# Attention's first four query tiles in the order fourth, third, second, first

## The chip, the cores and the metric

The kernel runs on one core of a Trainium2 chip. The metric is the device time of one execution in microseconds; before the change the median of 3 runs is 1814.17 us (1810.67 to 1814.73).

The core has these engines: TensorE (PE, matrix multiply; PEld is its weight load), VectorE (DVE), ScalarE (ACT), GpSimd (POOL) and SyncE (SP). SP does no arithmetic in this kernel; it issues nearly all DMAs, one after the other in program order, and stops at a DMA whose semaphore has not come.

## The reference, cut to what matters

The program is one layer of a decoder, for a prompt of 1024 tokens and for 8 running sequences ("samples") of one new token each. Token mixing has four heads of differential attention and a pooling part; then follows a mixture of 64 experts.

```python
def diff_weights(logits, mask, lam):
    p = jax.nn.softmax(jnp.where(mask, logits, -jnp.inf), axis=-1)
    return p[0] - lam * p[1]

def one_block(args):                     # prompt: one block of 128 query rows
    qb, i = args
    q_pos = i * Q_BLOCK + jnp.arange(Q_BLOCK)
    causal = k_pos[None, :] <= q_pos[:, None]
    logits = jnp.einsum('bqhmd,bkhmd->mbhqk', qb, k).astype(jnp.float32) * scale
    wts = diff_weights(logits, causal, lam)
    return jnp.einsum('bhqk,bkhe->bqhe', wts.astype(v.dtype), v)

def diff_attn_sample(q, k, v, lam, k_past, v_past):   # samples: 2048 old keys and values each
    ...
    return (jnp.einsum('bhqk,bkhe->bqhe', wts[..., :n_past], v_past)
            + jnp.einsum('bhqk,bkhe->bqhe', wts[..., n_past:], v))
# per layer
    o = rmsnorm(attend(q, k, v, lam), lw['subln_g']) * (1.0 - lam_init)
    m = jnp.concatenate([o.reshape(*o.shape[:2], ATTN_W), pz], axis=-1) @ lw['w_out']
    x = x + g1[:, None, :] * rmsnorm(m, lw['post_mix_g'])
    h2 = modulate(rmsnorm(x, lw['pre_ffn_g']), sh2, sc2)
    x = x + g2[:, None, :] * rmsnorm(moe_ffn(h2, lw), lw['post_ffn_g'])
```

The mask is causal, so the block of query rows i needs only keys and values 0 to (i + 1) * 128. The blocks do not depend on each other.

## The kernel before, in words

The kernel is written out by hand: each engine has its own list of instructions in program order, and semaphores tie the lists together. It has three blocks with a barrier of all engines between them: projections with the key scores of the samples (to about 340 us), attention (about 342 to 730 us), and routing with the experts (the rest).

The change lies in the attention block. There a loop of 32 steps, s = 0 to 31, goes over 8 query tiles of 128 rows and 4 heads: tile i = s // 4, head k = s % 4. Per step:
- TensorE, `scores(s + 1)`: queries of the next step times the keys it may see (L1278) into PSUM, and the causal mask added by a matmul with the identity (L1282). It waits for the exponentials of step s.
- VectorE, `maxima` (L1453), and ScalarE, `exponentials` (L1089), for each of the two softmaxes; then VectorE's `combine` (L1462 to L1467) makes the weights.
- TensorE, `turn(s)`: transposes of the weights, one per 128 keys (L1308); ScalarE, `turned(s)`, copies them to SBUF (L1098); TensorE, `product(s)`: times the values (L1317); VectorE, `o_copy` (L1475).

The width of all of these is (i + 1) * 128 key columns. The rest of a tile's path (normalising the heads, the output projection L1339, two RMS norms, transposes, router logits) follows in fixed steps of the next three tiles and has the same size for every tile. `turn_o` (L1324) comes at the end of steps 4, 8, 12, ... and waits for the norm of the heads (L1110 on ScalarE, L1480 and L1482 on VectorE).

The same loop also does the samples' value product. The 128 pages of `cache_v` (256 KB each) go through a ring of 7 buffers `vring`. SP issues a page (L984) when the page seven before it has been used. TensorE multiplies 11 pages in each step from 3 to 13 and 7 in step 14 (L1295), in groups: up to four behind the scores, up to four behind the transposes, the rest behind the product. The page weights `wV` for them are made by VectorE in step 2 (L1538), out of an exponential on ScalarE (L1196, behind step 0). In steps 0 to 3 ScalarE and VectorE also split `w_out` into a rounded part `w_hi` (L1200) and a rest `w_lo` (L1613).

```python
V_RING, V_FIRST, V_STEP = 7, 3, 11
def pages_of(s):
    return range(max(0, (s - V_FIRST) * V_STEP), max(0, min(NS * NPG, (s - V_FIRST + 1) * V_STEP)))
# SP, load_values(p)
    if p >= V_RING:
        sp.wait_ge(v_used, p - V_RING + 1)
    sp.dma_start(vring[p % V_RING][:, :], vals).then_inc(v_in[p % V_RING], 16)
```

Of the kernel before, what the change touches and what calls it, by code (L numbers as in the profile page):

```python
# [13 lines left out]
ACT = mybir.ActivationFunctionType  # L14
# [3 lines left out]
P = 128  # L18
D = 1024
KC = D // P  # L20
# [6 lines left out]
NH = 4  # L27
# [7 lines left out]
NE = 64  # L35
# [134 lines left out]
def build(nc, ins, outs):  # L170
# [7 lines left out]
    with ctx:  # L178
# [24 lines left out]
        ps = ctx.enter_context(nc.psum_tensor("ps", [P, 8, 512], F32))  # L203
# [5 lines left out]
        qT_d = dram("qT_d", (NH, P, SEQ))  # L209
        mix_d = dram("mix_d", (NT + 1, P, KC, P))  # L210
        x1_d = dram("x1_d", (NTOK, D))
# [16 lines left out]
        def c(name, rows=P):  # L228
            a, b = at[name]
            return const[0:rows, a:b]  # L230

        ident = c("ident")
# [625 lines left out]
        NI = NT * NH  # L858
        V_RING, V_FIRST, V_STEP = 7, 3, 11
        W_STEPS = 4  # L860

        def pages_of(s):
            return range(max(0, (s - V_FIRST) * V_STEP), max(0, min(NS * NPG, (s - V_FIRST + 1) * V_STEP)))
# [82 lines left out]
        with nc.Block() as block:  # L946
            @block.sync
            def _(sp):
                def load_q(i):
                    if i >= 2:  # L950
                        sp.wait_ge(s_done[0], NH * (i - 1))
                        sp.wait_ge(s_done[1], NH * (i - 1))
                    sp.dma_start(q_h[i % 2][:, :, :], qT_d[:, :, i * P:(i + 1) * P].rearrange("h p t -> p h t")
                                 ).then_inc(q_in[i % 2], 16)

                def load_pooled(i):
                    if i:
                        sp.wait_ge(lo_pool, i)
                    sp.dma_start(mixp[:, :, :], mix_d[i + 1, :, NH:, :]).then_inc(mixp_in, 16)

                def load_x(i):
                    if i:
                        sp.wait_ge(t2_made, i)
                        sp.wait_ge(x1_out, 16 * i)
                    sp.dma_start(x1b[:, :], x_prompt[0][i * P:(i + 1) * P, :]).then_inc(x_in, 16)

                def store_x1(i):
                    sp.wait_ge(x1_made, i + 1)
                    sp.dma_start(x1_d[i * P:(i + 1) * P, :], x1b[:, :]).then_inc(x1_out, 16)

                def store_h2(i):
                    sp.wait_ge(h2_made, i + 1)
                    sp.dma_start(h2_d[i * P:(i + 1) * P, :], h2b[:, :]).then_inc(h2_out, 16)

                def store_h2T(i):
                    sp.wait_ge(h2T_here, 2 * i + 2)
                    sp.dma_start(h2T_d[i + 1].rearrange("p (k t) -> p k t", k=KC), h2T[:, :, :]).then_inc(h2T_out, 16)

                def load_values(p):
                    page = sp.value_load(tbl[0:1, p:p + 1], min_val=0, max_val=cache_v.shape[1] - 1)  # L980
# [100 lines left out]
            @block.scalar  # L1081
            def _(act):
                def exponentials(s):
                    i = s // NH
                    for m in range(2):
                        act.wait_ge(nmax_here[m], s + 1)
                        if s >= 2:
                            act.wait_ge(wt_tr, s - 1)
                        act.activation(ex2[s % 2][m][:, 0:(i + 1) * P],  # L1089
                                       ps[:, 2 * m:2 * m + 2, :].rearrange("p b t -> p (b t)")[:, 0:(i + 1) * P], ACT.Exp,  # L1090
                                       bias=s2[s % 4][:, m:m + 1], accum_out=s2[s % 4][:, 2 + m:3 + m]).then_inc(exp_done[m], 1)

                def turned(s):
                    i = s // NH
                    act.wait_ge(wt_tr, s + 1)
                    if s >= 2:
                        act.wait_ge(pv_done, s - 1)
                    act.activation(wtsT[s % 2][:, 0:i + 1, :], ps[:, 4:6, :].rearrange("p b (k t) -> p (b k) t", t=P)[:, 0:i + 1],  # L1098
                                   ACT.Copy).then_inc(wt_here, 1)
# [60 lines left out]

                def logits(i):
                    act.wait_ge(r_mm, i + 1)
                    act.activation(lg[:, i + 1, :], ps[:, 7, 0:NE], ACT.Copy).then_inc(lg_here, 1)

                def decoded(seq):
                    act.wait_ge(dec_mm, seq + 1)
# [98 lines left out]
            def _(pe):  # L1265
                def scores(s):
                    i, h = s // NH, s % NH
                    if h == 0:
                        pe.wait_ge(q_in[i % 2], 16 * (i // 2) + 16)
                    if s == NI // 2:  # L1270
                        pe.wait_ge(dec_here, NS)
                    for b in range(i // 4 + 1):
                        n = min(512, (i + 1) * P - 512 * b)
                        for m in range(2):
                            if b == 0 and s:
                                pe.wait_ge(exp_done[m], s)
                            d = slice(m * HD, m * HD + HD)
                            pe.matmul(ps[:, 2 * m + b, 0:n], q_h[i % 2][d, h, :], kT[d, h, 512 * b:512 * b + n],  # L1278
                                      start=True, stop=True)
                    c0 = (i % 4) * P  # L1280
                    for m in range(2):
                        pe.matmul(ps[:, 2 * m + i // 4, c0:c0 + P], ident, c("causal"), start=False, stop=True,  # L1282
                                  skip_group_check=True).then_inc(s_done[m], 1)

                def values(p):
# [14 lines left out]
                def turn(s):  # L1300
                    i = s // NH
                    pe.wait_ge(w_made, s + 1)
                    if s:
                        pe.wait_ge(wt_here, s)
                    if s % NH == 1 and i:
                        pe.wait_ge(lo_att, i)
                    for j in range(i + 1):
                        last = pe.transpose(ps[:, 4 + j // 4, (j % 4) * P:(j % 4 + 1) * P], ex2[s % 2][0][:, j * P:(j + 1) * P], ident)  # L1308
                    last.then_inc(wt_tr, 1)

                def product(s):
                    i, h = s // NH, s % NH
                    pe.wait_ge(wt_here, s + 1)
                    if s:
                        pe.wait_ge(o_here, s)
                    for j in range(i + 1):
                        last = pe.matmul(ps[:, 6, 0:P], wtsT[s % 2][:, j, :], v_all[:, j, h * P:(h + 1) * P],  # L1317
                                         start=(j == 0), stop=(j == i))
                    last.then_inc(pv_done, 1)

                def turn_o(i):
# [124 lines left out]
            def _(dve):  # L1446
                own = Own(dve, dve2)

                def maxima(s):
                    i = s // NH  # L1450
                    for m in range(2):
                        dve.wait_ge(s_done[m], s + 1)
                        dve.tensor_reduce(s2[s % 4][:, m:m + 1],  # L1453
                                          ps[:, 2 * m:2 * m + 2, :].rearrange("p b t -> p (b t)")[:, 0:(i + 1) * P], AX_X,
                                          ALU.max, negate=True).then_inc(nmax_here[m], 1)

                def combine(s):

                    st_, n = s2[s % 4], (s // NH + 1) * P
                    for m in range(2):  # L1460
                        dve.wait_ge(exp_done[m], s + 1)
                    own(dve.reciprocal(st_[:, 4:6], st_[:, 2:4]))  # L1462
# [1213 lines left out]
```

## Time and profile before

| | |
|---|---|
| median of 3 runs | 1814.17 us |
| the profiled execution | 1815.26 us |
| its span, first to last instruction | 1813.5 us |
| PE busy | 1677.9 us (93%) |
| PEld busy | 1208.5 us (67%) |
| DVE busy | 1132.3 us (62%) |
| ACT busy | 887.8 us (49%) |
| POOL busy | 655.3 us (36%) |
| mean granted TensorE clock | 0.966 of full speed |

The busy shares are means over very different stages. The experts (from about 840 us on) keep TensorE busy without a break; the attention block, where the change lies, has its own waits. So it is read by stretches: the table of stretches gives the busy time of each engine and the granted clock (1.00 is the level of 2.4 GHz, 0.50 that of 1.2 GHz) between two times, the timeline gives instructions in order of time with the idle time before them in brackets and what ended it, and the table by shape gives the duration of one instruction of each width. Ends of matmuls are modelled, so the start of the next instruction is the better measure.

### The profile page before, as it was taken

The page shows a single profiled execution, that of the slowest core. Times are in us where ns is not written, and L with a number is a line of the kernel's source. Part 1 is how long each engine was busy: PE and PEld are TensorE (multiplying, and loading weights), DVE is VectorE, ACT ScalarE, POOL GpSimd, SP SyncE. Part 2 cuts the span into 40 slices and gives each one's busy share as a digit, 9 for nine tenths or more (in the row PEclk, how much of TensorE's full clock was granted, in tenths as well). Part 3 has the DMA queues.
Part 4 walks back from the last instruction along what each step waited for, and adds up shares of the span by engine and source line. Part 5 has one row for each costly group of instructions (what it writes and reads, how often), then busy time and mean ns, then how long its engine had stood idle before and what let it go on. Part 6 is the DMA issues. An engine that isn't in the chain of part 4 may idle for free.

```text
span 1813.5 us, 25609 instructions
## 1 busy us (share of the span) xinstructions
PE 1677.9 (93%) x8473; PEld 1208.5 (67%) x8474; DVE 1132.3 (62%) x1511; ACT 887.8 (49%) x1325; POOL 655.3 (36%) x555
## 2 busy tenths in 40 slices
PE   5999999588987998687999999999999999999997
PEld 4555555333356667365888888888888888888853
DVE  3355675532235556665777777777777777777746
ACT  1111111232345554135676667667666767666633
POOL 0056676300000000103555555555555555555410
PEclk8999999699999999788999999999999999999999
DMA  9588866767762113746989889999899999998874
GB/s 343 203 281 279 275 206 211 253 210 226 238 226 70 59 53 154 257 158 245 302 289 309 300 296 311 299 308 311 286 306 316 299 308 301 301 319 289 276 224 191
DMA packets 151909, 457.38 MB, mean 252 GB/s; under 512 B 29592, under 2 KB 39794, under 8 KB 126169
## 3 DMA queue, kind: packets, MB, share of 16 engines
q1 hardware_dynamic: 111097, 368.08, 55.3%
q0 software_dynamic: 30720, 69.83, 16.9%
q10 hardware_dynamic: 9960, 17.83, 2.9%
q8 instruction: 68, 1.11, 0.2%
q14 instruction: 64, 0.52, 0.1%
HBM read 403.40 MB, written 86.54 MB: 270 GB/s over the span
## 4 chain that ended last, share of the span: by engine, by line
PE 55%; DVE 2%; DMA 1%; ACT 1%; issue 1%; ACTq 0%; POOLq 0%; DVEq 0%
PE ps L2227 29%; PE ps L2244 14%; PE ps L2213 5%; PE ps L2532 2%; PE ps L1885 1%; PE ps L2251 1%; PE ps L2550 1%; PE ps L1856 1%; DMA acc_d<-y 1%; DMA xg<-h_d,tokb 1%; PE ps L1840 0%; DVE sums L1941 0%; DVE pairs L1908 0%; DVE a L2585 0%; DVE gsc L1911 0%
## 5 line engine op out<-in xcount | busy, mean ns | idle before, releaser
L2227 PE MATMUL ps<-hi_gu,xT_hi 128*128 128x512 f32 x768 | 309.8, 403 | 0.0
L2272 DVE TENSOR_TENSOR lo_gu<-raw_gu,hi_gu 128x1024 fp32r<-128x1024 f32 x256 | 304.2, 1219 | 4.5
L2227 PE MATMUL ps<-hi_gu,xT_lo 128*128 128x512 f32 x768 | 301.1, 392 | 0.0
L2227 PE MATMUL ps<-lo_gu,xT_hi 128*128 128x512 f32 x768 | 299.4, 390 | 0.0
L2166 ACT ACTIVATE hi_gu<-raw_gu 128x1024 fp32r<-128x1024 f32 x256 | 260.7, 1064 | 0.0
L2106 POOL DMA_INDIRECT xg<-h_d,tokb x96 | 102.4, 1066 | 395.5 <-PE ps L2213 345.7
L2125 POOL DMA_INDIRECT acc_d<-yb,tokb x96 | 227.9, 2373 | 43.7 <-ACT yb L2180 24.9
L602 PE MATMUL ps<-w_in_sb,hT 128*128 128x512 f32 x512 | 223.7, 594 | 1.1 <-ACT hT L466 1.1
L446 POOL TENSOR_TENSOR prod<-kring,qbc 128x512 f32<-128x512 f32 x128 | 158.8, 1270 | 176.1 <-DMA kring<-in_cache_k 120.2
L602 PEld LDWEIGHTS ps<-w_in_sb,hT 128*128 128x128 f32 x512 | 95.9, 190 | 117.6 <-issue 116.3
L2180 ACT ACTIVATE yb<-ps,wslot 128x1024 f32<-128x1024 f32 x96 | 106.9, 1114 | 137.5 <-PE ps L2244 137.5
L2227 PEld LDWEIGHTS ps<-hi_gu,xT_lo 128*128 128x128 f32 x768 | 144.5, 188 | 32.3
L2227 PEld LDWEIGHTS ps<-lo_gu,xT_hi 128*128 128x128 f32 x768 | 145.2, 189 | 28.0
L2227 PEld LDWEIGHTS ps<-hi_gu,xT_hi 128*128 128x128 f32 x768 | 145.3, 189 | 26.6
L2276 DVE TENSOR_TENSOR xT_lo<-ps,xT_hi 128x1024 fp32r<-128x1024 f32 x96 | 117.5, 1224 | 61.4 <-ACT xT_hi L2172 61.4
L2272 DVE TENSOR_TENSOR lo_dn<-raw_dn,hi_dn 128x1024 fp32r<-128x1024 f32 x128 | 153.4, 1219 | 2.3
L2244 PE MATMUL ps<-hi_dn,hT_hi 128*128 128x512 f32 x384 | 149.5, 389 | 1.7 <-DVE hT_lo L2297 1.7
L2244 PE MATMUL ps<-hi_dn,hT_lo 128*128 128x512 f32 x384 | 150.4, 392 | 0.0
L2244 PE MATMUL ps<-lo_dn,hT_hi 128*128 128x512 f32 x384 | 149.4, 389 | 0.0
L756 DVE TENSOR_REDUCE sc<-prod 128x8 f32<-128x512 f32 x128 | 86.5, 684 | 85.9 <-POOL prod L446 84.9
L2297 DVE TENSOR_TENSOR hT_lo<-ps,hT_hi 128x256 fp32r<-128x256 f32 x96 | 40.7, 424 | 149.5 <-ACT hT_hi L2203 149.5
L2166 ACT ACTIVATE hi_dn<-raw_dn 128x1024 fp32r<-128x1024 f32 x128 | 132.3, 1064 | 0.0
(343 smaller groups left out, 2609.9 us busy)
## 6 DMA issues: line engine op xcount, KB each, us to landing
raw_gu<-in_expert_w_gate SPq DMA_DIRECT2D x64, 1024.0 KB, 8.4
raw_gu<-in_expert_w_up SPq DMA_DIRECT2D x64, 1024.0 KB, 11.7
raw_dn<-in_expert_w_down SPq DMA_DIRECT2D x64, 1024.0 KB, 7.2
kring<-in_cache_k SPq DMA_DIRECT2D x128, 256.0 KB, 3.1
vring<-in_cache_v SPq DMA_DIRECT2D x128, 256.0 KB, 3.1
adaw<-in_ada_w ACTq DMA_DIRECT2D x7, 2048.0 KB, 12.4
adaw<-in_ada_w SPq DMA_DIRECT2D x5, 2048.0 KB, 15.1
w_in_sb<-in_w_in SPq DMA_DIRECT2D x4, 2048.0 KB, 20.4
```

What stands on the lines that cost most here:

```text
L446: pool.tensor_tensor(prod[g % 2][:, :], kring[g % 4][:, :], qbc[n % 2][:, :], ALU.mult).then_inc(prod_made, 1)
L602: m = pe.matmul(ps[:, bank, :], hT[:, k, :], w_in_sb[:, k, col * AW:(col + 1) * AW], start=(k == 0), stop=(k == KC - 1))
L756: dve.tensor_reduce(sc[:, p // NPG, p % NPG, :], prod[p % 2].rearrange("p (m d) -> p m d", d=HD), AX_X, ALU.add).then_inc(prod_read, 1)
L2106: pool.indirect_dma_start(out=xg[b % 2][:, :], out_offset=None, in_=h2_d[:, :], in_offset=bass.IndirectOffsetOnAxis(ap=tokb[:, b:b + 1], a ...
L2125: pool.indirect_dma_start(out=acc_d[b % 2][:, :], out_offset=bass.IndirectOffsetOnAxis(ap=tokb[:, b:b + 1], axis=0), in_=yb[b % 2][:, :], ...
L2166: act.activation(hi_cut(n, u), raw_cut(n, u), ACT.Copy).then_inc(hi_made, 1)
L2180: act.activation(yb[b % 2][:, :], ps[:, 4 + 2 * (b % 2):6 + 2 * (b % 2), :].rearrange("p b n -> p (b n)"), ACT.Copy, scale=wslot[b % 4][:, ...
L2213: last = pe.transpose(ps[:, k // 4, (k % 4) * P:(k % 4 + 1) * P], xg[b % 2].rearrange("t (p k) -> t k p", k=KC)[:, k, :], ident)
L2227: last = pe.matmul(ps[:, 2 + b % 2, :].rearrange("p (a f) -> p a f", a=2), x[b % 2][:, k, :], w[:, :, k * F:(k + 1) * F], start=(k == 0 an ...
L2244: last = pe.matmul(ps[:, 4 + 2 * (b % 2) + half, :], h[b % 2][:, ch, :], w[:, ch, cols], start=(ch == 0 and h is hT_hi and w is wh), stop= ...
L2272: dve.tensor_tensor(lo_cut(n, u), raw_cut(n, u), hi_cut(n, u).bitcast(F32), ALU.subtract).then_inc(lo_made, 1)
L2276: dve.tensor_tensor(xT_lo[b % 2].rearrange("p k t -> p (k t)"), ps[:, 0:2, :].rearrange("p b n -> p (b n)"), xT_hi[b % 2].bitcast(F32).rea ...
```

## The change

A table TILE_OF gives the tile that is taken at each turn: 3, 2, 1, 0, 4, 5, 6, 7. Where a step used its turn i = s // 4 for an address or a width, it now uses TILE_OF[i]. Buffers, semaphores, counts of semaphores, the order of instructions on each queue and the steps at which pages are loaded and used stay as they were. The diff, cut to its core (the loads and stores of the other tensors of a tile change their address in the same way):

```diff
+        TILE_OF = [3, 2, 1, 0, 4, 5, 6, 7]
...
-                    sp.dma_start(q_h[i % 2][:, :, :], qT_d[:, :, i * P:(i + 1) * P].rearrange("h p t -> p h t")
+                    sp.dma_start(q_h[i % 2][:, :, :], qT_d[:, :, TILE_OF[i] * P:(TILE_OF[i] + 1) * P].rearrange("h p t -> p h t")
...
                 def exponentials(s):
-                    i = s // NH
+                    i = TILE_OF[s // NH]
...
                 def turned(s):
-                    i = s // NH
+                    i = TILE_OF[s // NH]
...
-                    act.activation(lg[:, i + 1, :], ps[:, 7, 0:NE], ACT.Copy).then_inc(lg_here, 1)
+                    act.activation(lg[:, TILE_OF[i] + 1, :], ps[:, 7, 0:NE], ACT.Copy).then_inc(lg_here, 1)
...
-                    for b in range(i // 4 + 1):
-                        n = min(512, (i + 1) * P - 512 * b)
+                    t = TILE_OF[i]
+                    for b in range(t // 4 + 1):
+                        n = min(512, (t + 1) * P - 512 * b)
...
-                    for j in range(i + 1):
+                    for j in range(TILE_OF[i] + 1):
                         last = pe.transpose(ps[:, 4 + j // 4, (j % 4) * P:(j % 4 + 1) * P], ex2[s % 2][0][:, j * P:(j + 1) * P], ident)
...
                 def maxima(s):
-                    i = s // NH
+                    i = TILE_OF[s // NH]
...
-                    st_, n = s2[s % 4], (s // NH + 1) * P
+                    st_, n = s2[s % 4], (TILE_OF[s // NH] + 1) * P
```

On TensorE, from the scores of step 2 to the first page of the samples' values (kT and q_h are keys and queries, const holds identity and mask, ex the weights, wtsT their transposes, vring a page), before:

```order
L1278 MATMUL ps<-kT,q_h_4612 128x128 x2
L1282 MATMUL ps<-const 128x128 x2
L1308 MATMUL ps<-const,ex_10_4624 128x128
L1317 MATMUL ps<-v_all,wtsT_4627 128x128
L1278 MATMUL ps<-kT,q_h_4612 128x128 x2
L1282 MATMUL ps<-const 128x128 x2
L1308 MATMUL ps<-const,ex_00_4622 128x128
L1317 MATMUL ps<-v_all,wtsT_4626 128x128
L1278 MATMUL ps<-kT,q_h_4613 128x256 x2
L1282 MATMUL ps<-const 128x128 x2
L1295 MATMUL ps<-vring_4629,wV 4x512
```

and with the change (the lines of the file have moved down by one to three):

```order
L1280 MATMUL ps<-kT,q_h_4612 128x512 x2
L1284 MATMUL ps<-const 128x128 x2
L1310 MATMUL ps<-const,ex_10_4624 128x128 x4
L1320 MATMUL ps<-v_all,wtsT_4627 128x128 x4
L1280 MATMUL ps<-kT,q_h_4612 128x512 x2
L1284 MATMUL ps<-const 128x128 x2
L1310 MATMUL ps<-const,ex_00_4622 128x128 x4
L1320 MATMUL ps<-v_all,wtsT_4626 128x128 x4
L1280 MATMUL ps<-kT,q_h_4613 128x384 x2
L1284 MATMUL ps<-const 128x128 x2
L1297 MATMUL ps<-vring_4629,wV 4x512
```

No instruction changed its place; scores are four times as wide and there are four transposes and four products for one.

On VectorE, from the rest of `w_out` in step 1 to the weights of the pages in step 2, before:

```order
L1613 TENSOR_TENSOR w_lo<-w_raw,w_hi 128x1024 x2
L1475 TENSOR_SCALAR o_h<-ps,s_4648 128x128
L1462 RECIPROCAL s_4649<-s_4649 128x2
L1464 SCALAR_TENSOR_TENSOR s_4649<-s_4649,neglam 128x1
L1467 SCALAR_TENSOR_TENSOR ex_00_4622<-ex_01_4623,s_4649,ex_00_4622 128x128
L1453 TENSOR_REDUCE s_4650<-ps 128x1 x2
L1527 RECIPROCAL dm<-dm 128x64
L1530 TENSOR_SCALAR dm<-dm,neglam 128x32
L1533 TENSOR_TENSOR wV<-sc,dm 128x544
L1535 TENSOR_TENSOR wtmp<-sc,dm 128x544
L1538 TENSOR_TENSOR wV<-wV,wtmp 128x544
```

and with the change:

```order
L1616 TENSOR_TENSOR w_lo<-w_raw,w_hi 128x1024 x2
L1478 TENSOR_SCALAR o_h<-ps,s_4648 128x128
L1465 RECIPROCAL s_4649<-s_4649 128x2
L1467 SCALAR_TENSOR_TENSOR s_4649<-s_4649,neglam 128x1
L1470 SCALAR_TENSOR_TENSOR ex_00_4622<-ex_01_4623,s_4649,ex_00_4622 128x512
L1456 TENSOR_REDUCE s_4650<-ps 128x1 x2
L1530 RECIPROCAL dm<-dm 128x64
L1533 TENSOR_SCALAR dm<-dm,neglam 128x32
L1536 TENSOR_TENSOR wV<-sc,dm 128x544
L1538 TENSOR_TENSOR wtmp<-sc,dm 128x544
L1541 TENSOR_TENSOR wV<-wV,wtmp 128x544
```

Again every instruction keeps its place; the combination is four times as wide, and so are the maxima, whose row shows only their output.

On TensorE, at the end of step 14 and in step 15 (h2b is a later stage of an earlier tile), before:

```order
L1317 MATMUL ps<-v_all,wtsT_4626 128x128 x4
L1278 MATMUL ps<-kT,q_h_4612 128x512 x2
L1278 MATMUL ps<-kT,q_h_4612 128x128 x2
L1282 MATMUL ps<-const 128x128 x2
L1347 MATMUL ps<-const,h2b 128x128 x4
L1308 MATMUL ps<-const,ex_10_4624 128x128 x4
L1347 MATMUL ps<-const,h2b 128x128 x4
L1317 MATMUL ps<-v_all,wtsT_4627 128x128 x4
```

and with the change:

```order
L1320 MATMUL ps<-v_all,wtsT_4626 128x128
L1280 MATMUL ps<-kT,q_h_4612 128x512 x2
L1280 MATMUL ps<-kT,q_h_4612 128x128 x2
L1284 MATMUL ps<-const 128x128 x2
L1350 MATMUL ps<-const,h2b 128x128 x4
L1310 MATMUL ps<-const,ex_10_4624 128x128
L1350 MATMUL ps<-const,h2b 128x128 x4
L1320 MATMUL ps<-v_all,wtsT_4627 128x128
```

Here one transpose and one product stand where four stood; the scores of step 16 belong to the fifth tile and keep their width.

## Rows read from the trace of the kernel before

**Rows 1.** Stretches at half clock: us, busy us (count) by engine, clock, DMA share, GB/s

```profile
331.50:369.00 37.50, 18.19 (x69) 11.79 (x67) 24.58 (x45) 14.12 (x35) 7.26 (x6) 0.50 0.61 226
...
444.10:451.00 6.90, 5.32 (x20) 2.26 (x20) 3.85 (x10) 1.74 (x6) 0.00 (x0) 0.51 0.57 175
```

**Rows 2.** Waits of SP's queue from 342 to 540: us, times, longest

```profile
SPq L984 <- PE ps L1295: 22.8, 16, 9.5
```

**Rows 3.** Timeline of SP's issues: start, length, line, tiles, count

```profile
351.56 17.38 SPq L984 DMA_DIRECT2D vring<-in_cache_v  x8
...
420.31 24.78 SPq L984 DMA_DIRECT2D vring<-in_cache_v  x22
...
451.24 0.34 SPq L984 DMA_DIRECT2D vring<-in_cache_v  x1
...
518.75 2.51 SPq L984 DMA_DIRECT2D vring<-in_cache_v  x3
```

**Rows 4.** Groups by shape, 342 to 530: count | busy us, mean ns | idle before

```profile
L1453 DVE TENSOR_REDUCE s<-ps 128x1 f32<-128x512 f32 x8 | 5.1, 684 | 2.1 <-PE ps L1282 2.1
...
L1453 DVE TENSOR_REDUCE s<-ps 128x1 f32<-128x128 f32 x8 | 2.1, 287 | 3.3 <-PE ps L1282 3.1
...
L1467 DVE SCALAR_TENSOR_TENSOR ex<-ex,s,ex 128x512 f32<-128x512 f32 x3 | 2.3, 752 | 0.1
...
L1467 DVE SCALAR_TENSOR_TENSOR ex<-ex,s,ex 128x128 f32<-128x128 f32 x4 | 1.4, 356 | 0.1
...
L1089 ACT ACTIVATE ex<-ps,s 128x512 f32<-128x512 f32 x8 | 5.4, 684 | 0.0
...
L1089 ACT ACTIVATE ex<-ps,s 128x128 f32<-128x128 f32 x8 | 2.9, 365 | 3.6 <-DVE s L1453 3.6
...
L1098 ACT ACTIVATE wtsT<-ps 128x512 f32<-128x512 f32 x3 | 1.8, 597 | 13.7 <-PE ps L1308 13.7
...
L1098 ACT ACTIVATE wtsT<-ps 128x128 f32<-128x128 f32 x4 | 1.1, 277 | 4.6 <-PE ps L1308 4.6
```

**Rows 5.** Timeline of the opening, TensorE, ScalarE and VectorE

```profile
345.14 0.80 PE L1278 MATMUL ps<-kT,q_h 64*128 64x128 f32 x4 [11.20 <-DMA q_h<-qT_d]
345.87 1.22 PE L1282 MATMUL ps<-const 128*128 128x128 f32 x4
...
351.47 1.11 ACT L1196 ACTIVATE sc<-sc 128x1088 f32<-128x1088 f32 x1 [0.34 <-DVE sc L1603]
...
359.41 2.40 DVE L1613 TENSOR_TENSOR w_lo<-w_raw,w_hi 128x1024 fp32r<-128x1024 f32 x2
...
364.40 1.23 PE L1278 MATMUL ps<-kT,q_h 64*128 64x256 f32 x4
...
366.71 1.89 PE L1295 MATMUL ps<-vring,wV 128*4 128x512 f32 x8
```

**Rows 6.** Timeline of TensorE in two stretches of half clock

```profile
446.73 1.65 PE L1278 MATMUL ps<-kT,q_h 64*128 64x384 f32 x4
448.31 1.22 PE L1282 MATMUL ps<-const 128*128 128x128 f32 x4
...
631.87 1.75 PE L1308 MATMUL ps<-const,ex 128*128 128x128 f32 x7 [1.97 <-DVE ex L1467]
```

**Rows 7.** Timeline of TensorE at the end of steps 8 and 12 to 14

```profile
445.68 1.12 PE L1324 MATMUL ps<-const,o_h 128*128 128x128 f32 x4 [2.60 <-DVE o_h L1482]
...
511.32 1.02 PE L1295 MATMUL ps<-vring,wV 128*4 128x512 f32 x2 [4.02 <-DMA vring<-in_cache_v]
...
516.71 1.05 PE L1317 MATMUL ps<-v_all,wtsT 128*128 128x128 f32 x8
...
518.66 1.13 PE L1278 MATMUL ps<-kT,q_h 64*128 64x512 f32 x4
519.72 0.71 PE L1282 MATMUL ps<-const 128*128 128x128 f32 x4
520.36 1.04 PE L1295 MATMUL ps<-vring,wV 128*4 128x512 f32 x8
```

More of the change, by code:

```diff
@@ L958, in load_pooled @@
                         sp.wait_ge(lo_pool, i)
-                    sp.dma_start(mixp[:, :, :], mix_d[i + 1, :, NH:, :]).then_inc(mixp_in, 16)
+                    sp.dma_start(mixp[:, :, :], mix_d[TILE_OF[i] + 1, :, NH:, :]).then_inc(mixp_in, 16)
                 def load_x(i):
@@ L964, in load_x @@
                         sp.wait_ge(x1_out, 16 * i)
-                    sp.dma_start(x1b[:, :], x_prompt[0][i * P:(i + 1) * P, :]).then_inc(x_in, 16)
+                    sp.dma_start(x1b[:, :], x_prompt[0][TILE_OF[i] * P:(TILE_OF[i] + 1) * P, :]).then_inc(x_in, 16)
                 def store_x1(i):
                     sp.wait_ge(x1_made, i + 1)
-                    sp.dma_start(x1_d[i * P:(i + 1) * P, :], x1b[:, :]).then_inc(x1_out, 16)
+                    sp.dma_start(x1_d[TILE_OF[i] * P:(TILE_OF[i] + 1) * P, :], x1b[:, :]).then_inc(x1_out, 16)
                 def store_h2(i):
                     sp.wait_ge(h2_made, i + 1)
-                    sp.dma_start(h2_d[i * P:(i + 1) * P, :], h2b[:, :]).then_inc(h2_out, 16)
+                    sp.dma_start(h2_d[TILE_OF[i] * P:(TILE_OF[i] + 1) * P, :], h2b[:, :]).then_inc(h2_out, 16)
                 def store_h2T(i):
                     sp.wait_ge(h2T_here, 2 * i + 2)
-                    sp.dma_start(h2T_d[i + 1].rearrange("p (k t) -> p k t", k=KC), h2T[:, :, :]).then_inc(h2T_out, 16)
+                    sp.dma_start(h2T_d[TILE_OF[i] + 1].rearrange("p (k t) -> p k t", k=KC), h2T[:, :, :]).then_inc(h2T_out, 16)
                 def load_values(p):
@@ L1279, in scores @@
                                       start=True, stop=True)
-                    c0 = (i % 4) * P
+                    c0 = (t % 4) * P
                     for m in range(2):
-                        pe.matmul(ps[:, 2 * m + i // 4, c0:c0 + P], ident, c("causal"), start=False, stop=True,
+                        pe.matmul(ps[:, 2 * m + t // 4, c0:c0 + P], ident, c("causal"), start=False, stop=True,
                                   skip_group_check=True).then_inc(s_done[m], 1)
@@ L1315, in product @@
                         pe.wait_ge(o_here, s)
-                    for j in range(i + 1):
+                    t = TILE_OF[i]
+                    for j in range(t + 1):
                         last = pe.matmul(ps[:, 6, 0:P], wtsT[s % 2][:, j, :], v_all[:, j, h * P:(h + 1) * P],
-                                         start=(j == 0), stop=(j == i))
+                                         start=(j == 0), stop=(j == t))
                     last.then_inc(pv_done, 1)
```

## The prediction, made before the changed kernel ran

> **What bounds the kernel now.** I read the tables of stretches first, for the granted clock; then the waits of the DMA queue; then its timeline; then the timelines of the compute engines in the two places where the work of a step changes. "Step s" is one pass of the attention loop (tile s // 4 in the order taken, head s % 4); a "unit" is 128 key columns of it.
>
> The change lies in the first 16 of 32 attention steps, about 345 to 530 us. In those steps TensorE also consumes 128 value pages of 256 KB that the DMA queue SP loads into a ring of seven. The kernel forbids a page matmul before step 3. So the stretch falls into an opening (steps 0 to 2), a page stream (steps 3 to 14) and a short end. Each has its own limit.
>
> In the opening SP issues seven pages and stops: the eighth issue ends the row that begins at 351.56, 17.38 us later, so it starts at 368.61 (its own length is 0.33) [rows 3]. That is the longest of SP's waits for the page matmuls: 9.5 of 22.8 us in all [rows 2]. What ends it is the first page matmul at 366.71 [rows 5]. The reader is to see that nothing moves data there, and that TensorE stood at half clock, with 18.19 us of work in the 37.5 from 331.5 to 369.0 [rows 1].
>
> In the stream SP issues back to back. One row has 22 issues in 24.78 us, (24.78 - 0.33) / 21 = 1.16 us each [rows 3]. The 120 pages from 368.61 to the last issue at about 520.9 (the row at 518.75 has three in 2.51 us) take 152.3 us; at 1.16 us each they would take 139. All waits of SP on TensorE after the first come to 22.8 - 9.5 = 13.3 us [rows 2]. So between 369 and 521 the pace is mainly the rate of issue, and a smaller attention tile on TensorE does not speed it. What counts is when the stream starts, where TensorE holds it, and what follows its last page.
>
> **The change, part by part.** It removes and adds no instruction on SP, VectorE or ScalarE, and the number of matmuls and DMAs over the 16 steps is the same: 4+3+2+1 units for 1+2+3+4. DMAs keep place and size; only their addresses move. The shapes move: steps 0 to 3 get 4 units for 1, steps 4 to 7 get 3 for 2, 8 to 11 get 2 for 3, 12 to 15 get 1 for 4.
>
> Prices from the rows by shape, 4 units against 1 [rows 4]: a maximum 684 against 287 ns (+0.4 us), an exponential 684 against 365 (+0.32, two per step), the combination 752 against 356 (+0.4), the copy of the transposes 597 against 277 (+0.32). On TensorE, start to start at half clock, scores of 1 unit take 345.87 - 345.14 = 0.73 us [rows 5] and of 3 units 448.31 - 446.73 = 1.58 [rows 6], in a second stretch of half clock [rows 1]: 0.43 per unit, so 2.0 for 4 units (+1.3). Seven transposes at half clock take 1.75 us [rows 6], 0.25 each, so three more cost 0.7.
>
> Opening, along the path that ends in the first page matmul:
> 1. Scores of step 0 +1.3, first maximum +0.4, two exponentials +0.64: they end 2.3 us later.
> 2. Scores of step 1 (which wait for those exponentials) +1.3, transposes of step 0 +0.7, copy +0.32, exponentials of step 1 +0.64: 5.3 us later. The exponential over the decode scores had stood 0.34 us idle behind them for VectorE [rows 5], so it and the rounding of w_out behind it come 4.9 later, and so does the w_lo row.
> 3. Combination of step 1 +0.4, transposes +0.7, copy +0.32, exponentials +0.64. The w_lo work at 359.41 stood level with VectorE's own queue, so it moves by the whole sum: 7.0.
> 4. Combination of step 2 +0.4: 7.4. Behind it the maxima (+0.8) and the decode weights, about 8.2 later, are not last. Last is TensorE: transposes +0.7, copy +0.32, exponentials +0.64, scores of step 4 with 3 units for 2 +0.43. The first page matmul would come 9.5 us later if TensorE were still at half clock.
>
> At full clock from step 2 the transposes of that step cost +0.2, not +0.7. Scores and mask before the first page would take 0.8 (half of 1.58) + 0.64 (520.36 - 519.72) [rows 7], 1.44, where the old ones at half clock took 366.71 - 364.40 = 2.31 [rows 5] and the sum above adds 0.43: 1.3 less. The first four pages, which give SP its slots back, take 1.0 instead of 1.9 us [rows 5, 7]: 0.9 less. That makes 9.5 - 0.5 - 1.3 - 0.9 = 6.8. The stretch of half clock ends at 369.0 [rows 1], after TensorE had worked with little rest from the scores at 364.40 on [rows 5]. The new steps 1 and 2 hold such stretches already, so I take **+7**. Both ends stay: +9.5, and +5 where full clock comes in step 1 (its scores +0.3, mask 0.4 less, transposes +0.2: 1.9 less).
>
> The Trainium skill, TensorE: Matmul & The Clock Gate, section What's actually happening, says that half clock is the resting state and activity ends it; by that rule the fuller steps end it sooner, and the sum would use the +5. The rows show that half clock held through 18.19 us of work with gaps [rows 1], which is why I stay at 7.
>
> Stream. In steps 4 to 7 each step gains a unit of about 0.5 us on TensorE. I saw no long wait of SP there, so I charge one step's worth: +0.4 (bounds 0 and +2). In step 8 TensorE waits 2.60 us for the normalised heads, then does scores at half clock before the page that SP needs at 451.24 [rows 3, 6, 7]. That wait is a chain of small ScalarE and VectorE work that does not shrink with the tile; only one unit of product (0.25) and one of scores (0.43) go: **-0.7**.
>
> End. At 511.32 TensorE has waited 4.02 us for a page [rows 7]; from there on it is the late one. In step 13 the product falls from 8 records in 1.05 us to 2 (-0.75), in step 14 the scores from 1.06 (519.72 - 518.66) to about 0.3 (-0.75) and the transposes by 0.4: 1.9 together [rows 7]. But the last pages move up only with SP's issues, which the first of these lets go 0.75 earlier, so about -1.5 is left. The product of step 14 gives -0.75. From step 15 the copy on ScalarE -0.32; the product of step 15 gives nothing, since the chain into the next tile runs over ScalarE. Sum **-2.6** (bounds 0 and -4).
>
> Net: 7 + 0.4 - 0.7 - 2.6 = **+4.1 us**. Everything behind step 16 is the same work and starts that much later, since all engines meet at a barrier after attention. The profiled execution took 1815.26 us, 1.1 above the median of 1814.17; on the median the sum gives **1818.3**.
>
> **The rivals.**
> - *The start is given back* (chance 0.24). With the larger opening at full clock (+5), no loss in steps 4 to 7, and the whole 4 us of the end, +0.3 is left: about 1814.5. For it: TensorE has idle time in the stream. Against it: SP's own rate sets the stream, and a late start is not made up by a queue that issues at its rate.
> - *Faster: TensorE held the stream* (0.12). If the 13.3 us of waits after the first come from attention work, small tiles at the end free them. Say 9 us of them go, and 2.6 at the end: 7 - 9 - 2.6 = -4.6, 1809.6. It decides if SP's waits in the stream fall under 5 us. For it: the two long ones lie in steps 9 and 13. Against it: one follows the head chain, the other a page that landed late, and neither scales with the tile.
> - *Half clock stays* (0.14). The gaps between the larger opening steps keep TensorE at half clock to the first page (+9.5), and thin steps 8 to 15 bring another dip of some 3 us at double durations (+1.5). 9.5 + 0.4 + 1.5 - 0.7 - 2.6 = +8.1: 1822.3. For it: gaps of several us behind each combination remain. Against it: the fuller steps.
>
> **How the numbers follow.** The forecast has 0.5; its own range, from the bounds of opening and end, is +2 to +6.5, 1816 to 1820.7. A measurement here tells about 0.2% (3.6 us) from no change. The forecast case lies above that with a bit over half of its weight (0.28) and inside with 0.22. Half clock adds 0.14 to slower; the given-back case adds 0.22 to no change and 0.02 to faster; the faster case adds 0.12. That makes 0.14 faster, 0.44 no change, 0.42 slower. The range for 8 in 10 leaves out most of the faster case and the far end of the half-clock one: 1811 to 1823.
>
> **What would show it.** The first page matmul about 7 to 8 us later than 366.71; SP's longest wait grown from 9.5 to about 16; the last page issue some 6 us later than 520.9; the scores of step 16 about 4 later than 530.49; everything behind that shifted by the same amount. I am wrong if the opening adds under 4 us, if the stream from eighth to last page falls well below 150 us, or if step 16 starts where it did.

## The result, and the profile after

The changed kernel takes 1821.74 us (median of 11 runs, 1817.19 to 1825.97); the kernel before, run beside it, 1814.12 us (11 runs, 1810.67 to 1821.13). The ratio is 1.0033, with a 95% interval of 1.0021 to 1.0045: 6.0 us slower, between 3.8 and 8.2. (The medians themselves lie 7.6 apart; the text goes by the ratio.) The prediction had 4.1 slower. The profiled execution of after took 1821.74 us, its span 1820.0.

The opening, first. The stretches of after (columns as in [rows 1]; each follows on the one above):

```profile
337.20:361.10 23.90, 12.76 (x35) 7.16 (x36) 10.36 (x15) 7.55 (x13) 1.62 (x2) 0.50 0.74 273
361.10:364.60 3.50, 0.97 (x7) 0.54 (x5) 3.43 (x8) 0.94 (x4) 0.00 (x0) 0.99 1.04 380
364.60:368.00 3.40, 3.29 (x12) 2.28 (x12) 2.98 (x2) 3.29 (x7) 0.72 (x1) 0.50 0.07 24
368.00:371.40 3.40, 1.72 (x10) 0.94 (x8) 3.33 (x8) 0.40 (x2) 0.00 (x0) 1.00 0.00 0
371.40:378.20 6.80, 6.11 (x25) 3.32 (x24) 6.63 (x12) 4.23 (x9) 0.00 (x0) 0.50 0.00 0
```

Before, one stretch of half clock ran to 369.0 [rows 1]. Here full clock came at 361.1, earlier than before, was gone from 364.6 to 368.0, and was gone again from 371.4 to 378.2. TensorE had spent the two full-clock stretches about half idle or more, with 0.97 of 3.50 and 1.72 of 3.40 us of work. What stands in the last stretch is read from the timeline of after (start, length, engine, line, operation, count, idle before):

```profile
346.49 2.08 PE L1280 MATMUL ps<-kT,q_h 64*128 64x512 f32 x4 [12.38 <-DMA q_h<-qT_d]
...
359.58 2.36 DVE L1616 TENSOR_TENSOR w_lo<-w_raw,w_hi 128x1024 fp32r<-128x1024 f32 x2 [2.70 <-ACT w_hi L1201]
...
366.98 2.36 DVE L1616 TENSOR_TENSOR w_lo<-w_raw,w_hi 128x1024 fp32r<-128x1024 f32 x2 [0.42 <-ACT w_hi L1201]
...
370.77 0.66 PE L1310 MATMUL ps<-const,ex 128*128 128x128 f32 x4 [1.68 <-DVE ex L1470]
372.11 2.07 PE L1320 MATMUL ps<-v_all,wtsT 128*128 128x128 f32 x8 [0.69 <-ACT wtsT L1099]
374.12 1.65 PE L1280 MATMUL ps<-kT,q_h 64*128 64x384 f32 x4
375.70 1.22 PE L1284 MATMUL ps<-const 128*128 128x128 f32 x4
376.85 1.69 PE L1297 MATMUL ps<-vring,wV 128*4 128x512 f32 x8
378.51 0.66 PE L1310 MATMUL ps<-const,ex 128*128 128x128 f32 x4
```

The first page matmul starts at 376.85, 30.36 us after the first scores of attention; before it was 366.71 - 345.14 = 21.57 [rows 5]. The scores of step 4 take 375.70 - 374.12 = 1.58 us from start to start, just the half-clock price of [rows 6], and the mask behind them 1.15. The transposes and the product of step 2 in the kernel before, to be laid beside the rows at 370.77 and 372.11:

```profile
362.84 0.47 PE L1308 MATMUL ps<-const,ex 128*128 128x128 f32 x1 [2.38 <-DVE ex L1467]
...
363.68 0.79 PE L1317 MATMUL ps<-v_all,wtsT 128*128 128x128 f32 x2 [0.37 <-ACT wtsT L1098]
```

Its scores of step 4 follow at 364.40 [rows 5]. From the product's start to those scores it is 0.72 us before and 374.12 - 372.11 = 2.01 after.

SP's queue shows the same from its side: its waits for page matmuls from 342 to 540 (us, times, longest; before in [rows 2]), and its first row of page issues, cut at the eighth page as in [rows 3]:

```profile
SPq L985 <- PE ps L1297: 27.1, 15, 18.1
```

```profile
352.78 26.11 SPq L985 DMA_DIRECT2D vring<-in_cache_v  x8
```

The longest wait went from 9.5 to 18.1, the rest from 13.3 to 27.1 - 18.1 = 9.0. The eighth issue starts at 352.78 + 26.11 - 0.33 = 378.56.

The end of the pages on TensorE in after, to be laid beside [rows 7], and SP's row that ends with the last page issue (513.75 + 13.86 - 0.33 = 527.28):

```profile
518.50 1.86 PE L1297 MATMUL ps<-vring,wV 128*4 128x512 f32 x2 [2.85 <-DMA vring<-in_cache_v]
...
523.73 0.38 PE L1320 MATMUL ps<-v_all,wtsT 128*128 128x128 f32 x2
...
525.01 0.49 PE L1280 MATMUL ps<-kT,q_h 64*128 64x128 f32 x4
525.43 0.71 PE L1284 MATMUL ps<-const 128*128 128x128 f32 x4
...
535.72 1.35 PE L1280 MATMUL ps<-kT,q_h 64*128 64x512 f32 x8
```

```profile
513.75 13.86 SPq L985 DMA_DIRECT2D vring<-in_cache_v  x11
```

The product of step 13 fell from 1.05 to 0.38 us, the scores of step 14 from 1.06 to 0.42 (525.43 - 525.01). The scores of step 16 start at 535.72, 189.23 us after the first scores; before it was 185.34.

A second profile of each program (the last two runs below) shows what one trace can tell. All times are starts, counted from that execution's first scores of attention; the last column is the difference of the means.

| | before | before again | after | after again | predicted | measured |
|---|---|---|---|---|---|---|
| first page matmul | 21.57 | 21.62 | 30.36 | 30.82 | +7 to +8 | +9.0 |
| eighth page issued | 23.47 | 23.52 | 32.07 | 32.11 | +7 | +8.6 |
| last page issued | 175.78 | 173.41 | 180.78 | 182.24 | about +6 | +6.9 |
| scores of step 16 | 185.34 | 182.98 | 189.23 | 190.89 | about +4 | +5.9 |
| scores of step 20 | 219.12 | 216.75 | 224.32 | 224.35 | as step 16 | +6.4 |
| end of the program | 1468.35 | 1462.38 | 1473.46 | 1469.23 | +4.1 | +6.0 |

The reader is to see two things. The opening repeats to 0.1 us at the eighth issue, so its +8.6 is certain. The pages after it do not: from the eighth to the last issue the kernel before took 152.3 and 149.9, the changed one 148.7 and 150.1. Terms of 1 or 2 us in the stream can't be read from one trace of each. Nor did I foresee this: the repeats were to bring the scores of step 16 within 1 us of 185 and 189, and brought them at 182.98 and 190.89.

### The profile page after: what moved, and what is told of

Its sections match the earlier page's. It is cut to its first block, busy times and chain, and to the rows that moved or that the text cites. A ratio compares the mean times of both kernels' runs of the same rounds, so it can differ in the third digit from the quotient of the medians.

```text
span 1820.0 us, 25609 instructions
## 1 busy us (share of the span) xinstructions
PE 1683.3 (92%) x8473; PEld 1208.6 (66%) x8474; DVE 1133.0 (62%) x1511; ACT 888.5 (49%) x1325; POOL 655.2 (36%) x555
## 4 chain that ended last, share of the span: by engine, by line
PE 55%; DVE 2%; DMA 1%; ACT 1%; issue 1%; ACTq 0%; POOLq 0%; DVEq 0%
PE ps L2230 29%; PE ps L2247 14%; PE ps L2216 5%; PE ps L2535 2%; PE ps L1888 1%; PE ps L2254 1%; PE ps L2553 1%; PE ps L1859 1%; DMA acc_d<-y 1%; DMA xg<-h_d,tokb 1%; PE ps L1843 0%; DVE sums L1944 0%; DVE pairs L1911 0%; DVE a L2588 0%; DVE gsc L1914 0%
```

## The experiments

The theory: the opening delays the start of the pages and the rest of the program by about as much, and a small gain at the end of the pages remains. The rivals: the late start is made up; the wide tiles cost inside the stream; TensorE rather than SP sets the stream. Ratios are to the kernel before, on the same chip, with 95% intervals. "Scores of step 16" and "eighth issue" are counted as in the table.

**1. The small tile first, the wide ones in the middle**

```diff
-        TILE_OF = [3, 2, 1, 0, 4, 5, 6, 7]
+        TILE_OF = [0, 3, 2, 1, 4, 5, 6, 7]
```

> Order first, fourth, third, second: the opening keeps one unit, steps 4 to 7 have four, 8 to 11 three, 12 to 15 two. Theory A (the opening sets the start of the page stream, and a later start reaches the end): first page matmul about 1 us later than before (its step-4 scores are wider, 0.86), end about 1.3 earlier, so the time is that of before within 0.1% (-2 to +2 us). Rival B (the larger tiles in steps 4 to 7, or the reversed addresses, cost the time, not the opening): slower by 3 to 8 us, like the changed kernel.

Ratio 1.0014 (0.9998 to 1.0030): +2.5 us, between the two expectations, with an interval that reaches into both. The eighth issue is at 24.32, nearly where it was, so the late start does come from the first tile. But the stream took 155.5 us, with 2.41 us of SP's waiting ahead of page 37 (counted from page 0) where before had 0.44. SP's waits for page matmuls:

```profile
SPq L985 <- PE ps L1297: 28.0, 25, 10.5
```

They are 17.5 us without the longest, in 24 places (13.3 in 15 before). That four-unit tiles in steps 4 to 7 hold the stream is not shown by this. Ahead of the wait at page 37 TensorE has a stretch of half clock, which no trace of before has in that place; experiment 8 below, whose tiles in steps 4 to 7 have their old width, has such a stretch too, and waits 1.8 us ahead of the same page. First this run, then experiment 8:

```profile
402.30:405.80 3.50, 3.50 (x9) 2.65 (x9) 0.00 (x0) 0.00 (x0) 0.00 (x0) 0.51 0.70 219
```

```profile
411.00:414.50 3.50, 3.50 (x8) 1.84 (x7) 0.00 (x0) 0.00 (x0) 0.00 (x0) 0.51 0.70 242
```

**2. Only the first and the fourth tile swapped**

```diff
-        TILE_OF = [3, 2, 1, 0, 4, 5, 6, 7]
+        TILE_OF = [3, 1, 2, 0, 4, 5, 6, 7]
```

> Order fourth, second, third, first: only the tiles of steps 0 to 3 and 12 to 15 are exchanged, the middle is that of before. Theory A: as the changed kernel, +4 to +7 us against before; the first page matmul 8 to 9 us late. Rival B (middle tiles): near before, at most +2 us.

Ratio 1.0031 (1.0017 to 1.0045), the whole effect of the change. Eighth issue 31.84, scores of step 16 at 189.35. The two tiles in the middle make no difference that these runs can tell.

**3. The kernel before, its opening made longer on VectorE by seven additions in step 1**

```diff
+                    if s == 1:
+                        for _ in range(7):
+                            own(dve.tensor_tensor(t3[:, :], mods[:, G1, :], mods[:, B2, :], ALU.add))
+                            own.wait()
```

> The kernel before with seven additional VectorE additions of 128x1024 (about 1.22 us each, 8.6 us in all) in step 1, ahead of the page weights; nothing else moves, and no tile is smaller at the end. Theory A (a late start is passed on): first page matmul 8 to 9 us later, last page issue 6 to 9 later, time +6 to +9 us. Rival C (the stream has slack and gives a late start back): +0 to +3 us.

Ratio 1.0050 (1.0032 to 1.0068): +9 us. Eighth issue 8.45 later than in the kernel before (31.92), scores of step 16 (193.64) 8.3 later than in the first trace of before and 10.7 later than in the second. The tiles have their old widths here, so a late start alone, of the size that the change brings, is passed on whole. That rules out that it is given back.

```profile
SPq L984 <- PE ps L1295: 30.7, 17, 18.3
```

The longest wait is as in the changed kernel; without it 12.4 us are left, about what before had.

**4. and 5. VectorE's `w_lo` moved from steps 0 to 3 into steps 2 and 3, in the order of before and in that of after**

```diff
-                    if s < W_STEPS:
-                        for c8 in (2 * s, 2 * s + 1):
+                    if s in (2, 3):
+                        for c8 in range(4 * (s - 2), 4 * (s - 2) + 4):
```

> The kernel before with VectorE's rest of w_out (w_lo, eight pieces of 1.22 us) done in steps 2 and 3, behind the page weights, instead of two pieces in each of steps 0 to 3. Theory A: VectorE's work ahead of the page weights falls by 4.9 us; ScalarE's path allows the first page matmul 4 to 6 us earlier, and the time is 3 to 6 us less than before. Rival C (a start is not passed on): within 1.5 us of before.

> The changed kernel with VectorE's rest of w_out (w_lo) moved behind the page weights, in steps 2 and 3. Theory A (opening on the path): first page matmul 4 to 6 us earlier than in the changed kernel, time 3 to 6 us below it, so 0 to +3 us against before. Rival C: like the changed kernel, +5 to +7 us.

In the order of before: 1810.75 us, ratio 0.9983 (0.9966 to 1.0000), 3 us faster, with an interval that just reaches no change. The eighth issue is 4.88 us earlier, about the two rows of w_lo that left the opening (the second is the 2.40 of [rows 5]), and the scores of step 16 are 4.66 earlier than in the first trace of before, 2.30 earlier than in the second. So VectorE's queue lies on the path of the opening, and at least part of an earlier start is passed on.

In the order of after: ratio 1.0002 (0.9983 to 1.0020), no loss left that can be told. TensorE in that run, its first scores, and from step 2 over the first page to what stands behind it:

```profile
347.98 2.08 PE L1280 MATMUL ps<-kT,q_h 64*128 64x512 f32 x4 [12.36 <-DMA q_h<-qT_d]
...
365.54 0.60 PE L1310 MATMUL ps<-const,ex 128*128 128x128 f32 x4
366.83 1.16 PE L1320 MATMUL ps<-v_all,wtsT 128*128 128x128 f32 x8 [0.69 <-ACT wtsT L1099]
367.91 1.16 PE L1280 MATMUL ps<-kT,q_h 64*128 64x384 f32 x4
369.00 0.71 PE L1284 MATMUL ps<-const 128*128 128x128 f32 x4
369.75 1.04 PE L1297 MATMUL ps<-vring,wV 128*4 128x512 f32 x8
375.67 1.11 PE L1310 MATMUL ps<-const,ex 128*128 128x128 f32 x4 [4.88 <-DVE ex L1470]
```

The first page comes at 21.77 instead of 30.36, more than the 4 to 6 us expected. At the transposes of step 2 the run is already 6.7 us ahead: 365.54 - 347.98 = 17.56 against 370.77 - 346.49 = 24.28. The two `w_lo` rows of steps 0 and 1, 2.36 each in after, are 4.7 of that; most of the rest is VectorE's wait for `w_hi` ahead of the first of them, 2.70 in after, which left with it. The last 1.9 of the 8.6 go with the clock, since the same product, scores and mask that took 2.07, 1.65 and 1.22 in after are at full clock here. Full clock came 8.6 us after the first scores in this run, before the moved work could make a difference, so this last part may be chance. But the work only moved: the transposes of step 3 then wait 4.88 us for VectorE, SP waits 3.49 ahead of page 11, and of 9.25 us at the eighth issue 3.4 are left at the scores of step 16 (both against the first trace of after).

**6. and 7. SP's issue made cheap: page p is loaded from a fixed place, without the register that holds the page number**

```diff
-                    page = sp.value_load(tbl[0:1, p:p + 1], min_val=0, max_val=cache_v.shape[1] - 1)
-                    vals, = addressed(sp, cv[bass.ds(page, 1)].rearrange("o p d -> p (o d)"))
+                    vals = cv[p]
```

> The kernel before with the pages 0 to 127 loaded from fixed addresses: the read of the page table and its register work are left out (so other pages than asked for are used). Theory A says that SP's rate of issue, about 1.1 us a page, sets the stream: without the register work an issue takes about 0.4 us, the stretch from eighth to last page falls from 152 us to 100 to 130, set by the transfers and TensorE, and the time falls by 20 to 50 us. Rival D (transfers or TensorE set the stream): 145 us or more, time within 8 us of before.

> The changed kernel with the same fixed page addresses. Theory A: the opening's 8.6 us stays, and the difference to the kernel before with fixed pages is 3 to 8 us. Rival D: if TensorE sets the faster stream, the smaller tiles at its end give back more and the two come out within 2 us.

In the order of before: 1801.07 us, ratio 0.9913 (0.9884 to 0.9941), some 16 us faster. The stream went from 152.3 to 141.3 us only, between the two expectations. SP's waits in that run, the stretch of the stream, and TensorE's waits for pages in it:

```profile
SPq L983 <- PE ps L1294: 104.3, 57, 13.4
```

```profile
371.80:513.10 141.30, 126.80 (x551) 52.59 (x551) 40.21 (x91) 48.09 (x125) 1.05 (x3) 0.92 0.75 248
```

```profile
PE ps L1294 <- DMA vring<-in_cache_v: 10.2, 6, 2.5
```

Without the longest, SP waits 104.3 - 13.4 = 90.9 us of 141 for TensorE. So SP's rate is the limit of the stream in the kernel before, but a second limit stands 11 us behind it, mainly TensorE's own steps: TensorE is busy for 126.8 of the 141.3 us and waits 10.2 for pages. (The fixed places are other addresses too; the pages did not land sooner for it, the median from issue to landing was 4.4 us, against 3.1 before.) With the order of after the stream took 133.2 us, 8.1 less, while the eighth issue still came 8.6 later: the scores of step 16 are at 174.63 against 175.70. So in these two traces, where SP holds the pages less, the order of after wins back in the stream about what it loses in the opening. The times, 1806.78 (ratio 0.9951, 0.9929 to 0.9974) against 1801.07, do not say which of the two orders is better then: the intervals overlap.

**8. and 9. The opening alone, and the end alone: widths changed in one tile, the order left as before**

```diff
+        UNITS_OF = [3, 1, 2, 3, 4, 5, 6, 7]      # opening alone: 4 units in steps 0 to 3
+        UNITS_OF = [0, 1, 2, 0, 4, 5, 6, 7]      # end alone: 1 unit in steps 12 to 15
...
-                    i = s // NH
+                    i = UNITS_OF[s // NH]
```

> The order of before, but the first tile is computed with the width of four units in steps 0 to 3 (it sees keys that it should not, so its output is not the reference's); the end keeps its four units. Theory A: first page matmul 8 to 9 us late as in the changed kernel; scores of step 16 later by 6 to 9 us (the changed kernel has 3.9); step 18 at 8.7 us as before; time +6 to +9 us, as with the delay put in by hand. Rival C: the stream gives part back without a narrow end, scores of step 16 later by at most 5 us.

> The order of before, but the fourth tile attends only to the first 128 keys, with the width of one unit in steps 12 to 15 (its attention output is not the reference's). So the opening and the middle are those of before and only the end is that of the changed kernel. Theory A: first page matmul as before, scores of step 16 earlier by 2 to 5 us, and then a half-clock stretch in step 18 that the kernel before does not have, which takes 1 to 1.5 us of it back; time 1 to 4 us less than before. Rival E (the stretch in step 18 is chance, not the small tiles): step 18 takes 8.7 us as before.

Opening alone: ratio 1.0056 (1.0033 to 1.0079), +10 us. Eighth issue at 31.83, scores of step 16 at 194.30, against 23.5 and 183.0 to 185.3 in the two traces of before, so the late start is passed on whole here too. SP's waits, 15.8 us without the longest:

```profile
SPq L986 <- PE ps L1298: 33.8, 23, 18.0
```

End alone: ratio 0.9990 (0.9974 to 1.0005), not told from no change. From the last page's issue to the scores of step 16 it took 183.91 - 175.32 = 8.59 us; with a four-unit tile there it is 9.55 to 9.57 in both traces of before, in experiments 3 and 4 and with the opening alone. So 1.0 us of the end is certain. The scores of step 16 are 1.4 us earlier than in the first trace of before and 0.9 later than in the second, where 2 to 5 earlier was expected. And the scores of step 20 are only 0.15 us earlier than in the first trace, since step 18 grew from 8.7 to 10.3 us. This is the projection on TensorE in step 18, in the kernel before,

```profile
550.60 0.77 PE L1308 MATMUL ps<-const,ex 128*128 128x128 f32 x5 [2.12 <-DVE ex L1467]
551.12 0.47 PE L1339 MATMUL ps<-w_hi,mix_hi 128*128 128x512 f32 x1
...
555.17 1.35 PE L1278 MATMUL ps<-kT,q_h 64*128 64x512 f32 x8
```

and in the changed kernel:

```profile
555.52 1.20 PE L1310 MATMUL ps<-const,ex 128*128 128x128 f32 x5 [2.12 <-DVE ex L1470]
556.38 0.78 PE L1342 MATMUL ps<-w_hi,mix_hi 128*128 128x512 f32 x1
...
561.71 1.35 PE L1280 MATMUL ps<-kT,q_h 64*128 64x512 f32 x8
```

From the transposes to the next scores it is 4.57 and 6.19 us: a stretch of half clock has come here, on instructions that the change doesn't touch. Is it the small tile that brings it? The repeat tells.

**10. and 11. Both programs once more**

> The kernel before once more, for its stages: scores of step 16 come 185 us after the first scores, within 1 us; step 18 takes 8.7 us; what lies ahead of the first scores and behind the attention moves by 2 us either way.

> The changed kernel once more: scores of step 16 come 189 us after the first scores, within 1 us; step 18 takes 10.3 us, with half clock in it, if that stretch is due to the small tiles, and 8.7 if it is chance.

Single executions of 1811.11 and 1816.1 us, 5.0 apart. Their stages stand in the table above. The same instructions of step 18 in the second profile of after:

```profile
555.77 0.77 PE L1310 MATMUL ps<-const,ex 128*128 128x128 f32 x5 [2.12 <-DVE ex L1470]
556.29 0.48 PE L1342 MATMUL ps<-w_hi,mix_hi 128*128 128x512 f32 x1
...
560.32 1.35 PE L1280 MATMUL ps<-kT,q_h 64*128 64x512 f32 x8
```

Here it is 4.55 us, at full clock, in the same program. Of the seven traces with a one- or two-unit tile in steps 12 to 15 (after twice, experiments 1, 2, 5, 7 and 9), six have the long step 18; of the seven with the old tile there (before twice, 3, 4, 6, the opening alone, and 12 below), two have it. So the small end makes it likelier at most; it doesn't decide it. The Trainium skill, TensorE: Matmul & The Clock Gate, section What's actually happening, says that how many matmuls run slow at a start differs from run to run of one kernel; these two profiles of after show the like in the middle of a program, 6.19 against 4.55 us.

In the opening the second profile of after agrees with the first. TensorE ahead of the pages:

```profile
373.16 1.65 PE L1280 MATMUL ps<-kT,q_h 64*128 64x384 f32 x4
374.75 1.22 PE L1284 MATMUL ps<-const 128*128 128x128 f32 x4
375.90 1.27 PE L1297 MATMUL ps<-vring,wV 128*4 128x512 f32 x8
```

Scores and mask stand at half clock again.

**12. Before, with `w_hi` and `w_lo` both in steps 2 and 3**

The edit of experiment 4, in the lists of ScalarE and VectorE.

> The kernel before with both halves of the rounding of w_out (ScalarE's w_hi and VectorE's w_lo) in steps 2 and 3, behind the page weights. Theory A: the opening loses ScalarE's 4 us ahead of the exponentials too; first page matmul 6 to 9 us earlier than before, unless the first pages have not landed; time 4 to 8 us below before. Rival F (the late rounding then blocks steps 3 and 4 and SP waits there): no better than the late w_lo alone, -4 us or less gain.

1810.05 us, ratio 0.9980 (0.9965 to 0.9995): 3.6 us faster than before, and 0.7 faster than with `w_lo` alone, which is no difference that these runs can tell. Against experiment 4, the page weights are made at 14.61 us instead of 15.74, but the first page matmul comes only at 16.31 instead of 16.69, since it now waits for its page:

```profile
362.75 3.78 PE L1295 MATMUL ps<-vring,wV 128*4 128x512 f32 x8 [0.99 <-DMA vring<-in_cache_v]
```

This version beats both kernels, by 0.2% over the one before.

## Why the prediction came out as it did

**Opening: right in its path, short by 1.6 us, and near for the scores of step 4 by luck.** They start 27.63 us after those of step 0 (374.12 - 346.49), 8.4 later than before; the sum's steps at half clock gave about 9 up to there, or 8.6 with the transposes of step 2 at full clock, and those are at full clock (0.66 for four). But two errors nearly cancel in this. At the transposes of step 2 the delay was only 24.28 - (362.84 - 345.14) = 6.6 where the sum had 7.4; those of step 1 had run at full clock too. And behind them the sum let the scores wait for the exponentials (+0.64) and put the product of step 2 at nothing. That product stands right before the scores, and at half clock it took 2.01 us instead of 0.72, which is +1.29.

The step that failed is the next one: "the new steps 1 and 2 hold such stretches already, so I take +7". It took off 1.3 us for scores and mask at full clock, and 0.9 for the first four pages. Full clock did come early, at 361.1, but it went and came twice and was lost before it was of use there: scores and mask took 1.58 + 1.15 = 2.73 against 2.31 before, 0.4 more, as the half-clock sum has it, and the four pages took 1.66 (378.51 - 376.85) instead of 1.9. With the clock that the trace shows, the sum's own terms are 9.5, less 0.5 each for the transposes of steps 1 and 2 and 0.2 for the pages, 8.3; the product adds 0.65, which makes about 9. Measured are 8.6, in both traces; steps 0 and 1 had come out 0.3 shorter than the sum. In the second trace half clock held from 362.8 to 376.4 without a break, and the eighth issue came as late. The Trainium skill's rule, TensorE: Matmul & The Clock Gate, section What's actually happening, that activity ends the half clock, gave the +5; the trace agrees that fuller steps end it sooner (361.1 for 369.0), and shows that it doesn't stay ended. Experiment 5, where full clock held, shows how much of the credit of 2.2 us could have come: scores and mask take 369.75 - 367.91 = 1.84 and the pages 1.04, 0.9 each off the half-clock prices.

**The start is passed on: shown.** The forecast rested on it, and a rival with 0.24 denied it. A pure delay of 8.45 us came out as 8.3 or 10.7 at the scores of step 16, by the two traces of before (experiment 3), and the wide opening alone as +10 us of time (8). An earlier start by 4.88 came out as 4.66 or 2.30 (4).

**"Between 369 and 521 the pace is mainly the rate of issue, and a smaller attention tile on TensorE does not speed it": half right.** Cheap issues shorten the stream by 11 us (6), so the rate holds it; but by 11 only, where I had counted 13.3 us of waits beside a rate, and thought of no second limit of nearly the same height. For the change itself this mattered little: 0.4 - 0.7 predicted; and the stream from the eighth to the last issue, which holds the 0.75 of step 13 as well, came out 3.6 shorter in the first pair of traces and 0.2 longer in the second. What sizes it in between is not settled. SP's longest stop inside the stream, the one of step 8, did shrink: from issue to issue 6.49 us became 5.77 in the first pair and 7.16 became 5.34 in the second, where -0.7 was predicted. The rival *TensorE held the stream* set its own mark at waits under 5 us; they were 9.0 and 12.4.

**End: right in sign, its size open.** From the last issue to the scores of step 16 it takes 8.45 to 8.77 us in the six traces with a small tile there and issues of the old kind, about 1.0 less than the 9.55 to 9.57 of before, where the sum had about 1.9 left (2.6 less the 0.75 in the last issue). With the stream and the end together, -2.9 was predicted for scores of step 16 against the eighth issue (0.4 - 0.7 - 2.6), and the two pairs of traces have -4.7 and -0.7, mean -2.7.

**"Everything behind step 16 is the same work and starts that much later": right on average.** +5.9 at step 16, +6.4 at step 20, +6.0 at the end of the program, the last being also the measured ratio. In the first pair of traces 1.3 us were added between steps 16 and 20, with the half clock in step 18, but the repeat lacks it, so I don't put it down to the change.

**The half-clock rival** (0.14) was nearer in its opening (9.5 for 8.6) than the forecast (7), and too high in its sum (+8.1): its dips in the thin steps 8 to 15 were not what came. Measured +6.0 lies midway between +4.1 and +8.1.

The 1.6 us of the opening are most of the 1.9 by which the forecast fell short; the interval of the measurement, 3.8 to 8.2, holds both the forecast and this rival's +8.1, so the time alone doesn't choose between them. The median of 1821.74 lies 1 us above the forecast's own range, which ended at 1820.7, and inside the 1811 to 1823 for all cases.

## What to carry to other kernels

Before a wide piece of work is put ahead of a stream that a queue feeds at its own rate, ask what the stream's first transfer waits for: here time lost there came through whole as long as the queue set the pace, and of time gained there (work with slack moved behind the start) two to nearly five of five us were kept. Don't credit full clock to a chain with gaps in it because the clock may rise early; here it rose and fell twice before the work that was to gain by it. Price that work at the slow level unless rows show otherwise. Profile each program twice before a difference of 1 or 2 us in one stage is explained.

## What the runs showed of the hardware that was not expected

- The granted clock rose to 0.99 at 361.1 us, was back at 0.50 at 364.6, rose again at 368.0 and was back at 0.50 at 371.4, while TensorE waited 1.95 and 1.68 us on VectorE in steps 1 and 2 (below, the first of the two). I had expected it to stay up.

```profile
363.37 0.66 PE L1310 MATMUL ps<-const,ex 128*128 128x128 f32 x4 [1.95 <-DVE ex L1470]
```

- One program showed full clock and half clock on the same instructions in two executions (step 18: 4.55 and 6.19 us).
- A page issue whose address comes from a register held the stream, though its DMA instruction is 0.33 us of the 1.16 us from issue to issue [rows 3]; without the register work 120 pages went out in 141.3 instead of 152.3 us.
